# Where the large SBUF tensors begin: small tensors and a pad moved in front of them

## What was changed

The eight small tensors (`params` to `fetched_pairs`) are allocated before the large ones instead of between `x_tokens` and `weights_high`, and 64 unused bytes per partition are allocated behind them. With this `weights_raw`, the activations, `x_tokens`, the split weights and the arena all begin at multiples of 512 bytes. No instruction is added, removed or reordered; only SBUF addresses differ.

```diff
         RAW_SLOTS, MORE_RAW, SPLIT_SLOTS = 4, (9, 10, 5, 6, 0), 2
-        raw = sb("weights_raw", [P, RAW_SLOTS, SLOT])
-        act_hi = sb("act_high", [P, NC, SEQ], f32r)
-        act_lo = sb("act_low", [P, NC, SEQ], f32r)
-        with nc.sbuf_tensor("mid_scratch", [P, 2 * SLOT], f32) as mid_scratch:
-            pass
-        mid_hi = sb("mid_high", [P, NC, SEQ], f32r)
-        mid_lo = sb("mid_low", [P, NC, SEQ], f32r)
-        x_tm = sb("x_tokens", [P, NT, D])
         par = sb("params", [P, N_PARAMS])
         tiny = sb("tiny", [P, 264])
         layer_par = sb("layer_params", [P, N_LAYER_PARAMS])
...
         fetch_i = sb("fetched_pairs", [P, 4], mybir.dt.int32)
+        sb("up_to_512_bytes", [P, 16])
+        raw = sb("weights_raw", [P, RAW_SLOTS, SLOT])
+        act_hi = sb("act_high", [P, NC, SEQ], f32r)
+        act_lo = sb("act_low", [P, NC, SEQ], f32r)
+        with nc.sbuf_tensor("mid_scratch", [P, 2 * SLOT], f32) as mid_scratch:
+            pass
+        mid_hi = sb("mid_high", [P, NC, SEQ], f32r)
+        mid_lo = sb("mid_low", [P, NC, SEQ], f32r)
+        x_tm = sb("x_tokens", [P, NT, D])
         whi = sb("weights_high", [P, SPLIT_SLOTS, SLOT], f32r)
         wlo = sb("weights_low", [P, SPLIT_SLOTS, SLOT], f32r)
```

## The computation

```python
def reference(x, ...):
    x = first_block(x, ...)       # ends with: x = x + hierarchical_moe(rms_norm(x), ...)
    return second_block(x, ...)   # DEPTH_2 = 2 layers, then a final rms_norm

def hierarchical_moe(h, w_group, b_group, w_er, b_er, w_gate, w_up, w_down):
    ...                           # 2 of the 4 experts of one group of 4 per token
    def expert_block(args):
        xs, cs = args
        a = jnp.einsum('nd,edf->nef', xs, w_gate)
        u = jnp.einsum('nd,edf->nef', xs, w_up)
        hid = jax.nn.silu(a) * u * cs[:, :, None]
        return jnp.einsum('nef,efd->nd', hid, w_down)
    ...
```

## The kernel as it stood

| | |
|---|---|
| Time, median of 3 runs | 1114.77 us (1113.81 to 1114.87) |
| The profiled execution's own time | 1114.41 us |
| Its span in the profile | 1112.6 us |
| Mean granted TensorE clock | 0.997 of full speed |
| TensorE busy | 1096.7 us (99%) |
| VectorE busy | 743.9 us (67%) |
| ScalarE busy | 657.9 us (59%) |
| DMA | 244.25 MB, 220 GB/s over the span |
| The chain that ended last | TensorE 85%, VectorE 8%, ScalarE 3%, issue 2%, DMA 2% |

### One profiled run, no edit

The page is one execution under the profiler, slowest core; times in us unless marked ns, Lnnn a source line. Parts: engine busy times, 40 slices in busy tenths (PEclk is TensorE's granted clock), DMA queues, the critical chain, the costliest instruction groups (busy, mean ns, idle before and its releaser), DMA issues.

```text
span 1112.6 us, 19766 instructions
## 1 busy us (share of the span) xinstructions
PE 1096.7 (99%) x8205; PEld 969.7 (87%) x8205; DVE 743.9 (67%) x1062; ACT 657.9 (59%) x1097; POOL 39.4 (4%) x55
## 2 busy tenths in 40 slices
PE   9999999999999999999999999999999999999998
PEld 9888999998988887677777998898998998899896
DVE  6899968676999841422177647575987566555886
ACT  7497867744657851222255558576566557665653
POOL 0100000000001100000010000000000000000000
PEclk9999999999999999999999999999999999999999
DMA  9945443455578999999998372436456454345351
GB/s 348 320 153 170 159 164 114 130 196 180 186 264 297 348 372 384 387 388 387 387 339 287 123 262 79 154 111 226 150 176 230 151 188 152 118 149 190 118 187 57
DMA packets 120955, 244.25 MB, mean 220 GB/s; under 512 B 5362, under 2 KB 11794, under 8 KB 119969
## 3 DMA queue, kind: packets, MB, share of 16 engines
q1 hardware_dynamic: 116560, 230.86, 59.3%
q0 software_dynamic: 4160, 11.93, 3.0%
q10 hardware_dynamic: 144, 0.20, 0.0%
HBM read 237.48 MB, written 9.44 MB: 222 GB/s over the span
## 4 chain that ended last, share of the span: by engine, by line
PE 85%; DVE 8%; ACT 3%; issue 2%; DMA 2%; POOL 0%; DVEq 0%; POOLq 0%; SPq 0%; ACTq 0%
PE psum L727 33%; PE psum L616 8%; PE psum L1556 5%; PE psum L1566 4%; PE psum L632 4%; PE psum L2704 4%; PE psum L579 3%; PE psum L584 3%; PE psum L1607 2%; PE psum L1546 2%; DVE weights_low L468 2%; PE psum L2763 1%; PE psum L858 1%; PE psum L2683 1%; DMA arena<-in_w_expert_down 1%
## 5 line engine op out<-in xcount | busy, mean ns | idle before, releaser
L468 DVE TENSOR_TENSOR weights_low<-weights_raw,weights_high 128x1024 fp32r<-128x1024 f32 x244 | 290.8, 1219 | 130.5 <-ACT weights_high L457 129.8
L457 ACT ACTIVATE weights_high<-weights_raw 128x1024 fp32r<-128x1024 f32 x244 | 252.1, 1057 | 110.4 <-PE psum L727 55.2
L727 PE MATMUL psum<-act_high,weights_high 128*128 128x256 f32 x1040 | 297.2, 286 | 2.3 <-ACT arena L2802 2.3
L727 PE MATMUL psum<-act_high,weights_low 128*128 128x256 f32 x1040 | 289.0, 278 | 0.0
L727 PE MATMUL psum<-act_low,weights_high 128*128 128x256 f32 x1040 | 288.9, 278 | 0.0
L727 PEld LDWEIGHTS psum<-act_high,weights_high 128*128 128x128 f32 x1040 | 195.5, 188 | 13.1 <-issue 8.0
L727 PEld LDWEIGHTS psum<-act_high,weights_low 128*128 128x128 f32 x1040 | 195.7, 188 | 0.6 <-issue 0.5
L727 PEld LDWEIGHTS psum<-act_low,weights_high 128*128 128x128 f32 x1040 | 196.1, 189 | 0.0
L468 DVE TENSOR_TENSOR weights_low<-arena,weights_high 128x1024 fp32r<-128x1024 f32 x20 | 23.8, 1221 | 39.8 <-ACT weights_high L457 39.8
L616 PE MATMUL psum<-weights_high,act_low 128*128 128x512 f32 x120 | 47.3, 394 | 0.0
L616 PE MATMUL psum<-weights_high,act_high 128*128 128x512 f32 x120 | 47.2, 393 | 0.0
(11 more groups left out here) (549 smaller groups left out, 2552.4 us busy)
## 6 DMA issues: line engine op xcount, KB each, us to landing
weights_raw<-in_w_in SPq DMA_DIRECT2D x47, 1024.0 KB, 5.6
weights_raw<-in_w_merge SPq DMA_DIRECT2D x32, 1024.0 KB, 5.0
weights_raw<-in_w_expert_up SPq DMA_DIRECT2D x21, 1024.0 KB, 8.5
weights_raw<-in_w_expert_gate SPq DMA_DIRECT2D x18, 1024.0 KB, 8.9
weights_raw<-in_w_expert_down SPq DMA_DIRECT2D x16, 1024.0 KB, 10.2
arena<-in_w_expert_down SPq DMA_DIRECT2D x16, 1024.0 KB, 13.1
arena<-in_w_expert_gate SPq DMA_DIRECT2D x14, 1024.0 KB, 13.5
weights_raw<-in_w_out SPq DMA_DIRECT2D x12, 1024.0 KB, 5.1
```

Of the source, the lines that this page charges most:

```text
L457: nc.scalar.activation(hi_tile(i, r)[:, half_at(part, n)], raw_tile(i, n)[:, cols], ACT.Copy)\
L468: dve.tensor_tensor(lo_tile(i, r)[:, half_at(part, n)], raw_tile(i, n)[:, cols], hi_tile(i, r)[:, half_at(part, n)].bitcast(f32), ALU.subt ...
L727: last = pe.matmul(pair(g)[:, s * SEQ:(s + 1) * SEQ], b[:, k * 512 + s * P:k * 512 + (s + 1) * P], a[:, 4 * h + k, :], start=(h == 0 and k ...
```

## A guess before measuring

TensorE was taken to hold the end for most of the span, with DMA full in the expert stage. Half of 11 to 12 us (7.6 plus 4 at best) gave 1114.8 - 6 = 1109 us, between 1102 and 1115.5.

## Measured

The edit cost 1.3% of the run time.

The changed kernel took 1128.93 us (median of 4 runs, 1127.5 to 1129.95), against 1114.29 us (4 runs) for the kernel before beside it: a ratio of 1.0131, 95% interval 1.0113 to 1.0148. It is slower by about 15 us, where 1109 us were forecast.

A forecast was written before the change was run, and what follows sets the result against it.

The forecast's parts named there:

- some 6 us from faster landings: Expert stage: about half of the 11 to 12 us that faster landings could save at best; at least nothing.
- I expect nothing there: its operands keep their shapes and order: TensorE, which holds the end for most of the span: no effect expected from the moved addresses.
- an engine whose access to SBUF depends on where a tensor begins: Whole kernel: one of two ways the change can act, the other being DMA landings; no size given.
- The landings became faster, as forecast: Expert stage, about 400 to 564 us, DMA full at 377 to 387 GB/s: higher rate if unaligned pieces cost extra transfers.
- the extra transaction: DMA: the skill's cost for reads starting off a 256-byte boundary, 9 for each 2 KB instead of 8; unproven in runs.
- 7.6 and 4 us: Best savings: last expert tiles' landing 12.63 to 5.0 us, and perhaps half of the gathered rows' 8.61 us.
- It is gained where the chain waits for a landing: Expert stage: higher rate saves time at the 12.63 and 8.61 us landings, not in proportion; 11 to 12 us at best.
- The way to the other side: Expert stage: faster landings take SBUF from TensorE or VectorE, ending at 1118 us; slower was given 0.10.
- its 2% for this: Expert stage: slowdown assumed on its 164 us if landings take SBUF from TensorE or VectorE, ending at 1118 us.

## Looking back

### Why the prediction was wrong

The prediction expected nothing of TensorE, some 6 us from faster landings, and 1109 us. The kernel took 1128.93 us, 1.3% more than before.

**The main cause.** The step that failed is the one on TensorE, "I expect nothing there: its operands keep their shapes and order". The prediction had named an engine whose access to SBUF depends on where a tensor begins, and then put it at nothing for TensorE for a reason that says nothing of places. The change removed a difference in place between the two operands of TensorE's commonest product, in which a block of weights is loaded and 256 columns of activations stream past it. Before, the loaded weights and the streamed activations began 320 bytes apart within 512; after, both begin at the same place. A product with 256 streamed columns then follows the last after 120.0 ns instead of 113.3 or 117.8 ns, and over some 4,790 such products TensorE needs 574.3 us instead of 551.4, or 22.9 us more. Some 10 us came back elsewhere, most of it in the intervals in which TensorE waits for others, and a span of 1112.6 us became one of 1125.7. That it is the difference and not the alignment was shown both ways. With every large tensor moved by 128 bytes, so that nothing was aligned but the difference stayed 0, the kernel took 1128.96 us. With only the activations moved, to a difference of 320 bytes, and all weights and landings left aligned, it took 1113.91 us, 0.9989 of the kernel before (0.9976 to 1.0001); with only the weights moved, to a difference of 320 bytes again, 1114.85 us. At differences of 448 and 384 bytes it took 1122.88 and 1127.5 us. Why the difference between the two places matters isn't settled; no run looks inside TensorE.

The Trainium skill (page "SBUF — State Buffer", section "Who interferes with whom") lists TensorE's read of the streamed operand and its read of the weights as two independent ports, and says that TensorE never waits on anyone. Here the time of a product went from 113.3 or 117.8 ns to 120.0 ns by the places of these two operands alone; the measurement decides.

**The landings became faster, as forecast.** The rate with full DMA engines rose from 387 to 407 GB/s, 5%, and fell back to 388 GB/s when everything was moved off the boundary by 128 bytes; with the four slots of `weights_raw` aligned and the arena not, it was 397 GB/s. So the destination's alignment is the cause. Places at 0, 128, 320 and 448 bytes were tried, so a boundary of 256 bytes would fit as well as one of 512.

The Trainium skill (page "DMA: Bandwidth & Descriptors", section "How a descriptor splits into AXI transactions") states the extra transaction for reads, 9 instead of 8 for 2 KB, which would be an estimate of 12.5% at most. Here the destination moved and not the source, and the trace shows 5%.

**The gain from them was mis-sized: about 6 us forecast, about none measured.** With both operands at the same place and equal products, aligned against unaligned landings gave 1128.93 against 1128.96 us. With the activations moved so that the difference was 320 bytes again, and all landings aligned, the kernel took 0.9989 of the time of the kernel before: a gain of at the most 2.7 us by the interval. The prediction took two landings in the chain of waits, 12.63 us for the last expert tiles and 8.61 us for the gathered rows, and expected 7.6 and 4 us of them at best. The step "It is gained where the chain waits for a landing" counted them as time of the kernel, though the prediction itself says that TensorE runs without a gap there. The chain follows one path of work: the landing of 12.63 us held up a split, the split held up products, and beside it TensorE worked 13.00 of 13.00 us on others. It idled 1.59 us in the steps behind that landing and 0.59 us beside the gather. With all landings aligned and the difference back at 320 bytes, the long landing is out of the chain and TensorE's own work stands in its place, nearly as long: the idle time of 1.59 us became 0.52 us, and the gather still took 8.24 us.

**The way to the other side had the wrong mechanism.** The forecast saw faster landings taking SBUF from the engines, 1118 us; its 2% for this came from no row. With everything moved by 128 bytes and the landings back at 388 GB/s, TensorE's products still took 120.0 ns and the kernel 1128.96 us, so landings aren't what slowed it.

### What to carry to other kernels

A change of addresses alone can move a kernel bound by TensorE by more than 1%, so after any change to what is allocated, compare the lengths of long unbroken runs of products in both traces before looking for waits. Aligned destinations landed 5% faster here and gained next to nothing, so don't align all tensors alike for their sake: set the start of the streamed operand and that of the loaded one apart on purpose and measure a few differences. Here 320 bytes within 512 was good, and 0, 384 and 448 were not. A DMA step in the chain of waits is worth its length only if TensorE is idle beside it, which the busy time of that stretch tells.

### What the runs showed of the hardware

With the two operands at the same place within 512 bytes, products of 256 columns follow each other at a steady 120 ns. At a difference of 320 bytes the same code runs at one of two rates, 113.3 or 117.8 ns, and nearly always keeps to one for a whole unbroken run: of the 107 runs of 20 and more such products in the kernel before, 64 average 113 to 114 ns, 40 average 117 to 118 ns, and 3 lie between. The kernel before shows both in the same step of its two layers; its chain has

```profile
605.04 10.91 PE psum L727 x96
...
862.47 11.31 PE psum L727 x96
```

which are 113.6 and 117.8 ns for a product. What chooses between them was not tested; if all 4,790 products took 113.3 ns instead of their mean of 115.1, TensorE would need 8.6 us less for them, by estimate. With the weights alone moved to a difference of 320 bytes, a run of 144 products went at the slower rate, 117.8 ns, where the kernel before had 113.3 ns; the total, 1114.85 us, was that of the kernel before.

Products of 512 columns, where activations are loaded and weights stream, go the other way. They took 229 to 230 ns at a difference of 320, 227 ns at 0, and 232 to 233 ns at 384 and 448 (medians of the largest group); at 1.6 ns less in the mean, 1,090 of them are 1.7 us less in the changed kernel. The expert products of 512 columns that stream a split weight tile past activations held in the arena (`picked`) have a difference of 0 in every kernel, as arena and split weights moved together. Worked out from the traces, they averaged 228.0 to 228.7 ns in all seven kernels: where the difference stayed, moving the tensors changed their time by less than 1 ns.

A period of 512 bytes was assumed from the start. One of 128 bytes doesn't fit, as 320 and 448 would then be the same difference and took 115.1 to 115.7 and 117.4 ns; one of 256 bytes would fit all four differences.
